# Weights in 1 MB transfers of 8 KB rows: slabs loaded in pairs, modulation tiles whole, half as many slots of twice the size

**Profiler page.** One profiled execution on the slowest core, in us unless ns is written; L12 is line 12 of the kernel. 1 busy time (PEld: TensorE's weight loads), 2 busy tenths in 40 slices (PEclk: granted clock), 3 DMA queues, 4 the chain that ended last, 5 costly groups with the idle time before them and its releaser, 6 DMA issues.

```text
span 974.7 us, 8126 instructions; the slowest of 8 cores (964.0 to 974.7 us)
## 1 busy us (share of the span) xinstructions
PE 721.3 (74%) x2990; PEld 350.9 (36%) x2990; DVE 413.4 (42%) x774; ACT 176.8 (18%) x296; POOL 4.2 (0%) x10
## 2 busy tenths in 40 slices
PE   2477779999998667155799889677676676766675
PEld 1344446788786434034345343111111111111111
DVE  3699897897689761753477530000000000000001
ACT  5323234531141220104233111000000000000000
POOL 0000001000000000000000000000000000000000
PEclk9999899997999897567699879999999999999999
DMA  8999999989899999989988999999999999999996
GB/s 267 332 326 333 326 328 320 302 252 286 238 333 323 330 325 331 332 298 312 280 268 279 301 335 325 336 327 337 324 338 320 337 330 327 336 328 336 323 334 240
DMA packets 83128, 305.85 MB, mean 314 GB/s; under 512 B 9233, under 2 KB 9489, under 8 KB 82065
## 3 DMA queue, kind: packets, MB, share of 16 engines
q1 hardware_dynamic: 83090, 305.34, 96.2%
HBM read 304.78 MB, written 0.52 MB: 313 GB/s over the span
## 4 chain that ended last, share of the span: by engine, by line
DMA 61%; PE 24%; DVE 8%; issue 3%; SPq 3%; ACT 1%; DVEq 0%; ACTq 0%
DMA raw<-in_wstream 39%; DMA modw<-in_mstream 22%; PE ps L455 8%; PE ps L467 7%; DVE modw L1194 4%; PE ps L651 2%; SPq L372 1%; PE ps L676 1%; PE ps L551 1%; DVE wlo L1179 1%; PE ps L661 1%; PE ps L518 1%; SPq L380 1%; PE ps L884 1%; DVE xs L1295 0%
## 5 line engine op out<-in xcount | busy, mean ns | idle before, releaser
L455 PE MATMUL ps<-raw,u_own 128*64 128x512 f32 x704 | 187.1, 626 | 77.4 <-DMA raw<-in_wstream 74.4
L1454 DVE TENSOR_TENSOR hT<-gs,ps 128x256 f32<-128x256 f32 x11 | 4.6, 421 | 370.6 <-ACT gs L994 370.6
L1194 DVE CUSTOM_DVE_ANT_0 modw<-modw,silu_c,vec 128x1024 f32<-128x1024 f32 x96 | 122.2, 1282 | 66.0 <-DMA modw<-in_mstream 65.1
L1194 DVE CUSTOM_DVE_ANT_0 modw<-modw,silu_c,msum 128x1024 f32<-128x1024 f32 x96 | 122.4, 1281 | 38.0 <-DMA modw<-in_mstream 37.5
L455 PE MATMUL ps<-raw,hT 128*64 128x512 f32 x352 | 94.3, 616 | 34.1 <-DMA raw<-in_wstream 33.5
L455 PEld LDWEIGHTS ps<-raw,u_own 128*64 128x64 f32 x704 | 38.9, 137 | 223.7 <-DMA raw<-in_wstream 201.6
L467 PE MATMUL ps<-whi,hmH 128*128 128x512 f32 x208 | 88.5, 426 | 18.3 <-DVE wlo L1179 18.3
L467 PE MATMUL ps<-wlo,hmH 128*128 128x512 f32 x208 | 84.5, 406 | 0.0
L467 PE MATMUL ps<-whi,hmL 128*128 128x512 f32 x208 | 84.5, 406 | 0.0
L467 PE MATMUL ps<-hmH,whi 128*128 128x512 f32 x96 | 42.0, 437 | 39.4 <-DVE hmL L1489 39.4
L989 ACT ACTIVATE gu_tok<-ps 128x512 f32<-128x512 f32 x11 | 6.6, 597 | 335.8 <-PE ps L455 335.8
(11 more groups left out here) (228 smaller groups left out, 588.6 us busy)
## 6 DMA issues: line engine op xcount, KB each, us to landing
raw<-in_wstream SPq DMA_DIRECT2D x368, 512.0 KB, 18.7
modw<-in_mstream SPq DMA_DIRECT2D x192, 512.0 KB, 11.4
xT<-in_xt SPq DMA_DIRECT2D x4, 1024.0 KB, 14.3
w1s<-in_w SPq DMA_DIRECT2D x4, 1024.0 KB, 17.9
tab<-in_tabs SPq DMA_DIRECT2D x1, 900.0 KB, 6.6
narrow_w<-in_narrow SPq DMA_DIRECT2D x1, 512.0 KB, 22.9
x1T<-in_x_own SPq DMA_DIRECT2D x1, 512.0 KB, 9.1
out_y<-x1T SPq DMA_DIRECT2D x2, 256.0 KB, 2.0
```

Source lines behind the costliest of these rows:

```text
L455: ins = mm(ps[a * OWN:(a + 1) * OWN, bank, 0:cols], x, w[:, a * cols:(a + 1) * cols], start=first, stop=last)
L1194: V.tensor_tensor_reduce(out=w, in0=w, in1=silu_c[:, half * W:(half + 1) * W], scale=1.0, scalar=msum[:, column] if half else vec[:, V_B + ...
```

**Old kernel.**

- median of 3 runs: 967.63 us (967.4 to 988.91)
- the profiled execution: its time, its span: 976.93 us, 974.7 us
- TensorE busy: 721.3 us (74%)
- VectorE busy: 413.4 us (42%)
- ScalarE busy: 176.8 us (18%)
- read from HBM by this core: 304.78 MB, 313 GB/s over the span
- DMA packets: 83128, of which 82065 under 8 KB
- chain that ended last: DMA 61%, TensorE 24%, VectorE 8%

**Reference program.**

```python
mod = silu(c) @ w_mod + b_mod                       # (2048) @ (2048 x 12288)
sh_a, sc_a, g_a, sh_f, sc_f, g_f = jnp.split(mod, 6, axis=-1)
hmix = modulate(rms_norm(x, norm_mix_gain), sh_a, sc_a)
proj = hmix @ w_in                                  # pooling, GLA, NSA columns
mix = jnp.concatenate([pool_out, gla_out, nsa_out], axis=-1) @ w_out
x = x + g_a[:, None, :] * mix
hf = modulate(rms_norm(x, norm_ffn_gain), sh_f, sc_f)
gate_h, up_h = jnp.split(hf @ w_ffn_in, 2, axis=-1)
x = x + g_f[:, None, :] * ((silu(gate_h) * up_h) @ w_ffn_out)
```

**Patch.** Slab s and slab s + 1 (s even) lie side by side in memory and are loaded by one transfer of 1 MB with 8 KB rows, into one slot of twice the size. The number of slots halves: 3, 7, 8 and 16 in place of 6, 14, 16 and 33. A transfer waits until both slabs that were in its slot are used, and the semaphore of a slot is raised once both have landed. A modulation tile is one transfer of 1 MB and one VectorE instruction of 128 x 2048; its slots are 2 kept, 1 early and 1 late. The tile that held the half sums goes. In the head the order of the splits on ScalarE and VectorE, and of modulation tiles among them, shifts, and `key_square_mean` waits for the last modulation tile that used the late slot.

```diff
-RAW_IN, RAW_Q, RAW_OUT, RAW_FFN = 6, 14, 16, 33
+RAW_IN, RAW_Q, RAW_OUT, RAW_FFN = 3, 7, 8, 16
...
-MOD_KEPT, MOD_EARLY, MOD_LATE = (0, 1, 2, 3), (4, 5, 6), (7, 8, 9)
-MOD_SLOTS = 10
+MOD_KEPT, MOD_EARLY, MOD_LATE = (0, 1), (2,), (3,)
+MOD_SLOTS = 4
...
-        raw = [at(f"raw{i}", [P, W]) for i in range(RAW_IN)]
+        raw = [at(f"raw{i}", [P, 2 * W]) for i in range(RAW_IN)]
...
-        modw = [at(f"modw{i}", [P, W]) for i in MOD_KEPT]
+        modw = [at(f"modw{i}", [P, D]) for i in MOD_KEPT]
...
+        def raw_slab(s):
+
+            return raw[RAW_RING[s // 2][0]][:, s % 2 * W:(s % 2 + 1) * W]
...
-            def load_slab(s):
-                slot, before, fill = RAW_RING[s]
+            def load_pair(s):
+
+                slot, before, _ = RAW_RING[s // 2]
                 if before is not None:
-                    sp.wait_ge(*raw_free(before))
+                    for old in (before, before + 1):
+                        sp.wait_ge(*raw_free(old))
...
-                sp.dma_start(raw[slot][:, :], wstream[s * P:(s + 1) * P, :]).then_inc(raw_landed[slot], 16)
+                sp.dma_start(raw[slot][:, :], wstream[s // 2 * P:(s // 2 + 1) * P, :]).then_inc(raw_landed[slot], 16)
...
             for k in range(KD):
-                for m in range(4 * k, 4 * k + 4):
+                for m in (2 * k, 2 * k + 1):
                     load_mod(m)
                 if k == 0:
                     sp.dma_start(narrow_w[:, :, :].rearrange("p a b -> p (a b)"), narrow).then_inc(narrow_landed, 16)
-                for s in range(4) if k == 0 else range(k + 3, min(k + 4, KD)):
-                    load_slab(s)
+                    load_pair(0)
+                if k % 2 == 0:
+                    load_pair(k + 2)
...
-            for n in range(KD, SLABS):
-                load_slab(n)
+            for n in range(KD + 2, SLABS, 2):
+                load_pair(n)
...
-            def mod_slab(m):
-
-                (tile, half), (slot, _, fill) = mod_place(m), MOD_RING[m]
...
-                V.tensor_tensor_reduce(out=w, in0=w, in1=silu_c[:, half * W:(half + 1) * W], scale=1.0,
...
+            def mod_tile(m):
+
+                column, (slot, _, fill) = mod_column(m), MOD_RING[m]
+                w = modw[slot][:, :]
                 dve.wait_ge(mod_landed[slot], 16 * fill)
...
+                V.tensor_tensor_reduce(out=w, in0=w, in1=silu_c[:, :], scale=1.0,
+                                       scalar=vec[:, V_B + column:V_B + column + 1], op0=ALU.mult, op1=ALU.add,
+                                       accum_out=modc[:, column:column + 1]).then_inc(mod_steps, 1)
...
             def key_square_mean():
+                dve.wait_ge(mod_steps, LATE_MODS)
...
-                mod_slab(4 * k + 1)
-                if k:
+                else:
+                    low_part(k)
                     low_tokens(k - 1)
-                mod_slab(4 * k + 2)
                 scale_tokens(k)
                 if k == 0:
                     low_part(0)
-                mod_slab(4 * k + 3)
-                dve.wait_ge(mod_steps, 4 * k + 4)
+                mod_tile(2 * k + 1)
+                dve.wait_ge(mod_steps, 2 * k + 2)
...
-                if k + 1 < KD:
-                    low_part(k + 1)
```

More of the change, by code:

```diff
@@ L66 @@
 W1_USED = QB + 14
-RAW_IN, RAW_Q, RAW_OUT, RAW_FFN = 6, 14, 16, 33
+RAW_IN, RAW_Q, RAW_OUT, RAW_FFN = 3, 7, 8, 16
 SPLITS = 3
 def ring_table():
-    turns = ((K0, [*range(RAW_IN)]), (QB, [*range(RAW_Q)]), (OB, [*range(10, RAW_OUT), *range(10)]),
-             (FB, [*range(10, RAW_OUT), *range(10), *range(RAW_OUT, RAW_FFN)]))
+    turns = ((K0, [*range(RAW_IN)]), (QB, [*range(RAW_Q)]), (OB, [*range(5, RAW_OUT), *range(5)]),
+             (FB, [*range(5, RAW_OUT), *range(5), *range(RAW_OUT, RAW_FFN)]))
     last, fills, rows = {}, {}, []
-    for s in range(SLABS):
+    for s in range(0, SLABS, 2):
         first, order = 0, turns[0][1]
@@ L82, in ring_table @@
                 first, order = start, slots
-        slot = order[(s - first) % len(order)]
+        slot = order[(s - first) // 2 % len(order)]
         fills[slot] = fills.get(slot, 0) + 1
@@ L104, in split_before @@
     return s - SPLITS
-MODS = 2 * 6 * KD
-MOD_HEAD = 4 * KD
-MOD_RATE = {K0 + 3: 1, K0 + 4: 2, K0 + 5: 2, K0 + 6: 2, CB + 4: 4, K1 + 2: 4, K1 + 5: 4}
+MODS, MOD_HEAD = 6 * KD, 2 * KD
+MOD_HALVES = {K0 - 4: 1, K0 - 3: 1, K0 - 2: 1, K0 - 1: 1, K0 + 3: 1, K0 + 4: 2, K0 + 5: 2, K0 + 6: 2, CB + 4: 4, K1 + 2: 4,
+              K1 + 5: 4}
 MOD_AT = {}
-_m = MOD_HEAD
+_m, _halves = MOD_HEAD, 0
 for _s in range(K0 - 4, FB):
[L113 to L116, removed]
+    _halves += MOD_HALVES.get(_s, 3 if _s < UB else 1 if _s < GB + 4 or _s >= ATT else 0)
+    while _m < MODS and _halves >= 2:
+        MOD_AT.setdefault(_s, []).append(_m)
+        _m += 1
+        _halves -= 2
 assert _m == MODS
@@ L119 @@
 X_OWN_AT = FB + 4
-MOD_KEPT, MOD_EARLY, MOD_LATE = (0, 1, 2, 3), (4, 5, 6), (7, 8, 9)
-MOD_SLOTS = 10
+MOD_KEPT, MOD_EARLY, MOD_LATE = (0, 1), (2,), (3,)
+MOD_SLOTS = 4
 def mod_table():
-    last, fills, rows, turn = {}, {}, [], 0
+    last, fills, rows = {}, {}, []
     for m in range(MODS):
-        at = MOD_SLAB.get(m, 0)
-        order = MOD_KEPT + (MOD_EARLY if m < MOD_HEAD else MOD_LATE if CB + 5 <= at < QB else ())
+        order = MOD_KEPT + (MOD_EARLY if m < MOD_HEAD else MOD_LATE if CB + 5 <= MOD_SLAB[m] < QB else ())
         free = [slot for slot in order if slot not in last]
@@ L140, with mod_column @@
 MOD_RING = mod_table()
-def mod_place(m):
-    return KD * (m % 2) + m // 4 if m < MOD_HEAD else m // 4 * 2 + m % 2, m % 4 // 2
+LATE_MODS = 1 + max(m for m in range(MODS) if MOD_RING[m][0] in MOD_LATE)
+def mod_column(m):
+    return KD * (m % 2) + m // 2 if m < MOD_HEAD else m
 V_GMIX, V_GFFN, V_B, V_GKB, V_PSC, V_POS, V_SLOPE, V_ROW, V_END = 0, 16, 32, 128, 130, 134, 166, 174, 558
@@ L221, in layer_kernel @@
         vec = at("vec", [P, V_END])
-        modc, msum = at("modc", [P, 6 * KD]), at("msum", [P, 6 * KD])
+        modc = at("modc", [P, 6 * KD])
         acol, rstd4 = at("acol", [P, KD]), at("rstd4", [P, T])
@@ L241, in layer_kernel @@
         kcn, kcT = at("kcn", [P, 2, DH], F32, hm_base + 10 * KB), at("kcT", [P, P], F32, hm_base + 11 * KB)
-        raw += [at(f"raw{i}", [P, W], F32, split_base + (i - RAW_IN) * 4 * KB) for i in range(RAW_IN, 12)]
-        raw += [at(f"raw{i}", [P, W], F32, hm_base + (i - 12) * 4 * KB + 24 * KB) for i in range(12, RAW_Q)]
-        raw += [at(f"raw{i}", [P, W], F32, hm_base + (i - RAW_Q) * 4 * KB + 12 * KB) for i in range(RAW_Q, RAW_OUT)]
+        raw += [at(f"raw{i}", [P, 2 * W], F32, split_base + (i - RAW_IN) * 8 * KB) for i in range(RAW_IN, 6)]
+        raw += [at("raw6", [P, 2 * W], F32, hm_base + 24 * KB), at("raw7", [P, 2 * W], F32, hm_base + 12 * KB)]
         mix = at("mix", [P, KD, OWN], F32, hm_base + 20 * KB)
@@ L256, in layer_kernel @@
         place[0] = keep
-        raw += [at(f"raw{i}", [P, W], F32, xb + (i - RAW_OUT) * 4 * KB) for i in range(RAW_OUT, RAW_OUT + 8)]
-        raw += [at(f"raw{i}", [P, W], F32, mod_base + (i - RAW_OUT - 8) * 4 * KB) for i in range(RAW_OUT + 8, RAW_OUT + 14)]
-        raw += [at(f"raw{i}", [P, W], F32, hm_base + (i - RAW_OUT - 14) * 4 * KB) for i in range(RAW_OUT + 14, RAW_FFN)]
+        raw += [at(f"raw{i}", [P, 2 * W], F32, xb + (i - 8) * 8 * KB) for i in range(8, 12)]
+        raw += [at(f"raw{i}", [P, 2 * W], F32, mod_base + (i - 12) * 8 * KB) for i in range(12, 15)]
+        raw.append(at("raw15", [P, 2 * W], F32, hm_base))
         rb = place[0]
@@ L264, in layer_kernel @@
         narrow_w, xrstd = at("narrow_w", [P, KD, 64], F32, rb + 32 * KB), at("xrstd", [P, S], F32, rb + 36 * KB)
-        modw += [at(f"modw{i}", [P, W], F32, rb + (38 + 4 * n) * KB) for n, i in enumerate(MOD_EARLY)]
-        modw += [at(f"modw{i}", [P, W], F32, rb + (34 + 4 * n) * KB) for n, i in enumerate(MOD_LATE)]
+        modw += [at("modw2", [P, D], F32, rb + 38 * KB), at("modw3", [P, D], F32, rb + 34 * KB)]
         kT, v_tok = at("kT", [P, 2, S], F32, rb), at("v_tok", [P, T, U], F32, rb + 4 * KB)
@@ L342, in layer_kernel @@
         block = ctx.enter_context(nc.Block())
+        def raw_slab(s):
+            return raw[RAW_RING[s // 2][0]][:, s % 2 * W:(s % 2 + 1) * W]
         def split_parts(s):
-            n, w = split_slot(s), raw[RAW_RING[s][0]]
+            n, w = split_slot(s), raw_slab(s)
             if s >= K0 or s % 2:
-                return whi[n][:, :], wlo[n][:, :], w[:, :]
+                return whi[n][:, :], wlo[n][:, :], w
             at = s // 2 % 2 * U
@@ L351, in split_parts @@
                     wlo[n][:, at:at + U].rearrange("p (a c) -> p a c", a=2),
-                    w[:, :].rearrange("p (a c) -> p a c", a=2)[:, :, 0:2 * P])
+                    w.rearrange("p (a c) -> p a c", a=2)[:, :, 0:2 * P])
         def raw_free(s):
@@ L359, in _ @@
         def _(sp):
-            def load_slab(s):
-                slot, before, fill = RAW_RING[s]
```

(58 more changed lines are left out.)

**After the run.** The kernel now needs 5.5% more time.

The changed kernel takes 1018.65 us (median of 4 runs, 1014.53 to 1028.86) against 967.51 us on the same chip: 1.0546 times as long, 95% interval 1.0488 to 1.0603. The prediction was 970 us, with a range of 947 to 988.

The account below looks back on a forecast made before the run. The prediction took weight transfers to bound the kernel and summed 967.6 - 3 (rate) + 6 (slots) + 1.2 (tail) - 1 (VectorE) to about 971 us, called 970, range 947 to 988.

Parts of the forecast that it names:

- What bounds the kernel is its transfers: Head and whole feed-forward stage: DMA engines 0.99 to 1.00 busy at 328 to 330 GB/s, so weight transfers bind.
- VectorE isn't the limit where DMA is full, so its instructions bring 0 to 2 us: Head: half as many modulation instructions save only their fixed part, a gain of 0 to 2 us.
- The rate gains 0 to 0.5%: Where the DMA engines are full: 8 KB rows raise the rate by 0 to 0.5%, 0 to 5 us.
- Fewer, paired slots lose 4 to 8 us more: 200 to 250 us, 450 to 500 us and similar stretches: waits for slots lose a quarter more, 4 to 8 us.
- The tail gets 1.2 us longer: After the last transfer: one more slab is multiplied, two matmuls of 616 ns, so 1.2 us later.
- The way to the other side: Full engines: 8 KB packets move 340 GB/s, not 330; about 943 us; chance of over 2% faster 0.16.

**Why the prediction was wrong.**

**Main cause.** The kernel became slower (967.51 to 1018.65 us) because TensorE went through most of the attention stage at half its clock. There its matmuls wait at every second step for a combination on VectorE (the weighting and summing of a head pair's output), and VectorE works in program order. In the changed kernel a modulation tile stood right ahead of the combination, landed late (VectorE idle for 2.39 us) and took 2.35 us. TensorE idled 2.31 us, its granted clock went to 0.50 (from 0.81 on this core, from 1.00 on others), and it stayed there almost to the end of the stage: 6.55 us a step in place of 3.49, the DMA engines at 179 to 182 GB/s in place of 289 to 326. Runs show it from both sides. With these tiles loaded one pair of slabs earlier, the changed kernel took 997.15 us, 1.0266 times the kernel before; with the same order of transfers and the tile also moved from its place right ahead of the combination, 975.08 us, 1.0038 times. With a single delay of 3.6 us on VectorE put into the kernel before, that one took 1008.26 us, 1.0382 times.

**"What bounds the kernel is its transfers."** True, and still true of the kernel after in the feed-forward stage (DMA share 1.00). But it only says that time is lost where the DMA engines aren't full, and the prediction then sized those stretches by slots alone.

**"VectorE isn't the limit where DMA is full, so its instructions bring 0 to 2 us."** This is the step that failed. VectorE did become less busy (413.4 to 397.0 us), and that brought nothing one can see. What counted was when one instruction could start (its tile landed 2.39 us late), its length, 2.35 us in place of 1.28, and what stood behind it. The prediction went by busy time, means and the DMA share; the order of VectorE's work between two steps of attention, which a timeline of 10 us shows, is no part of it, and TensorE's clock is no term of its sum.

**"The rate gains 0 to 0.5%."** Too small: the full engines moved 338 to 342 GB/s in place of 330 to 331, about 3%, worth 25 us. With each 1 MB slot filled by two transfers with 4 KB rows again, the changed kernel moved 330 GB/s and took 1042.5 us, in a single run. The evidence for the low figure, 310 GB/s during the first loads, was from the start-up of the kernel and said nothing of the rate later. The Trainium skill, "DMA: Bandwidth & Descriptors", section "Why small descriptors are slow (HBM only)", gives each packet a fixed overhead of about 3 cycles beside one cycle for each 32 bytes. An estimate from that page is (2 x 131) / 259 = 1.012, so 1.2% for packets of 8 KB in place of 4 KB; the direction agrees with the trace, and the measured 3% is more than double.

**"Fewer, paired slots lose 4 to 8 us more."** The mechanism was right and the size too small. Take as shortfall the time lost because the DMA engines move less than at their full rate: for each stretch, its length times one minus its GB/s over the full rate. From 150 to 300 us it was 15 to 19 us on all cores before; after, it was 21 to 25 us on six cores, and 34 and 37 us on the two whose granted clock was 0.79 there. From 450 to 500 us it grew from 3 to 9 us to 10 to 19 us. The kernel with the tile loaded earlier and moved from ahead of the combination has this cost and, on all cores but one, not the clock's: 41 to 68 us of shortfall up to 900 us, by core, in place of 31 to 44 before the change. It eats most of the 25 us of the rate, which is why that kernel, too, is no faster than the one before (ratio 0.9995 to 1.0082). Which slots, of the slabs or of the modulation, cost what between 150 and 300 us wasn't separated.

**"The tail gets 1.2 us longer."** It didn't show. The last transfer of each chain of waits, before and then after:

```profile
948.06 18.58 DMA raw<-in_wstream
```

```profile
981.79 30.45 DMA raw<-in_wstream
```

From its landing to the end of the span are 974.7 - 966.6 = 8.1 us before, and 1020.3 - 1012.2 = 8.1 us after.

**The way to the other side,** full engines at 340 GB/s and a time of about 943 us, had the rate right. It fell by the shortfall: on the slowest core 121 us in place of 51.

**Whether half of the change would have done.** Slabs in pairs with the modulation as before took 1020.87 us, whole tiles with single slabs 1012.73 us. Either holds up VectorE work that TensorE waits for. With paired slabs two halves go out only behind each 1 MB pair, and VectorE waited 2.74 us for one ahead of a combination. With whole tiles it was a combination on five cores and the first scores of the loop on three. Loading the tiles one pair earlier, in their place right ahead of the combination, gave 997.15 us: on six cores the gaps at the combinations shrank to 0.6 us or less and the clock fell later, and on the two others a tile still landed late ahead of the first scores.

**What to carry to other kernels.**

Before an instruction or a transfer on an in-order engine is made twice as long, look at a timeline of one step of the loop: what stands behind it, who waits for that, and how much slack there is. Where TensorE works in short groups that wait for other engines, price a gap by the matmul time that may follow at the lower clock, and not by its own length. If a change moves bytes faster and the time rises, split the span into bytes at the full rate and the shortfall by stretch; the gain and the loss are then seen apart.

**What the runs showed of the hardware.**

On all eight cores of the changed kernel a gap of TensorE of 1.0 to 4.1 us early in this loop was followed by a granted clock of 0.50; it had been 0.81 on the cores of one die and 1.00 on those of the other. Smaller gaps went either way. All eight cores of the kernel before stayed at 1.00 through a gap of 0.56 us, three of them through one of 0.76 to 1.00 us near the end of the loop, and with slabs in pairs and the modulation in halves one core stayed there through 0.95 us. But in the kernel with the tile moved from ahead of the combination, one core fell to 0.50 after 0.56 us, with two delays of 0.1 to 0.2 us ahead of it. And with the tiles loaded earlier, a gap of 1.4 to 3.4 us ahead of the first scores was followed by a lasting 0.50 on two cores, while six were back at 0.81 or 1.00 within 10 us. So no length of a gap tells the two cases apart here.

With the one delay in the kernel before, 3.16 us of idle time took the clock from 1.00 to 0.50, and on the slowest core it stood there from 510 to 570 us although TensorE counted as busy 9.4 to 10 of every 10 us. It rose only in the last steps of the loop. The Trainium skill, "TensorE: Matmul & The Clock Gate", section "HAM oscillation — how this bites in real kernels", tells of waits for data after which the next matmuls run at the low clock, and the trace agrees. Its section "Part 1: The HAM clock gate" has a busy engine come back to the full clock; these 60 us, busy by the profile's modelled spans, did not, and here the measurement decides. Why this loop doesn't raise the clock, when the same loop keeps it up once it is there, wasn't tested: at 0.50 each step still has 1.61 us and 1.50 us in which the weight load stands idle, so the spans may count waiting as work.

In the feed-forward stage (700 to 900 us), with all 8 cores loading, slabs in transfers of 1 MB with 8 KB rows moved 336 to 343 GB/s a core, and slabs in 512 KB with 4 KB rows 328 to 333 GB/s, in every kernel run here.
